# Gated attention's old state from rows of x, in an eight-core decoder layer in float32

## The diff under test

The values of the older rows are no longer made. With X the old rows, K the decayed keys and W the values' weights, the old state K^T (X W) is made as (X^T K)^T W: "rows" chunks bring X by rows (four, 112 of 128 partitions), `keys_by_rows` makes 16 tiles of X^T K, each scaled by g_attn and split into high and low parts, and `values` multiplies them with the values' weights, which are now two own panels (5 and 6) that also give the values of the 70 own rows. The row scale of the norm is squared for the keys of old rows (inv_rms_keys). The units are 20 in place of 28; the order of the early chunks and the places of the cache copies change. In the schedule below the new lines are shown without the old ones.

```diff
-UNITS, UNIT0 = 28, 12
+UNITS, UNIT0 = 20, 4
 
 EARLY = {3: [(0, (0, 1))], 4: [(1, (0, 1))], 5: [(2, (0, 1, 2)), (0, (2,))], 6: [(3, (0, 1, 2)), (1, (2,))]}
 
 EARLY_N = [sum(len(EARLY.get(i, ())) for i in range(h + 1)) for h in range(HEADS)]
-_rest = [(g, kc) for g in range(1, 5) for kc in range(4)]
-AFTER = [[_rest.pop(0) for _ in range(2 if u == 0 or u > 8 else 1)] for u in range(UNIT0)]
+VALUES = (5, 6)
 ORDER = [("own", 0, kc) for kc in range(4)]
-for _u in range(UNITS):
-    ORDER += [("unit", _u, 0)] + [("own", g, kc) for g, kc in (AFTER[_u] if _u < UNIT0 else [])]
+for _u in range(UNIT0):
+    ORDER += [("unit", _u, 0)] + [("own", _u + 1, kc) for kc in range(4)]
+for _kc in range(4):
+    ORDER += [("rows", 0, _kc)] + [("own", g, _kc) for g in VALUES]
+for _u in range(UNIT0, UNITS):
+    ORDER += [("unit", _u, 0)]
     if _u >= UNIT0 and _u % 2 == 0:
         ORDER += [("out", g, kc) for g, kcs in EARLY.get((_u - UNIT0) // 2, ()) for kc in kcs]
 UNIT_C = [ORDER.index(("unit", u, 0)) for u in range(UNITS)]
-OWN_C = [[ORDER.index(("own", g, kc)) for kc in range(4)] for g in range(5)]
+OWN_C = [[ORDER.index(("own", g, kc)) for kc in range(4)] for g in range(7)]
+ROWS_C = [ORDER.index(("rows", 0, kc)) for kc in range(4)]
...
+COPY_AT = UNIT_C[2:4] + [c + i for c in ROWS_C for i in range(2)] + UNIT_C[UNIT0:UNIT0 + 4]
...
     KAO, g = place("gla_k_old", [BLK, NBLK, GH * DK], o_g)
-    VAO, g = place("gla_v_old", [BLK, NBLK, GH * DV], g)
+    KH, g = place("gla_k_high", [BLK, NBLK, GH * DK], g, F32R)
+    KL, g = place("gla_k_low", [BLK, NBLK, GH * DK], g, F32R)
+    o_xk = g
     LAO, g = place("log_decay_old", [BLK, NBLK, GH * DK], g)
     LL, _ = place("log_decay_low", [BLK, NBLK, GH * DK], g - NBLK * GH * DK * 4, F32R)
     EO, g = place("decay_old", [BLK, NBLK, GH * DK], g)
+
+    XKH, r2 = place("x_keys_high", [P, KC, GH * DK], o_xk, F32R)
+    XKL, r2 = place("x_keys_low", [P, KC, GH * DK], r2, F32R)
+    assert r2 <= g
...
-                return A["w_own"][n, kc] if kind == "own" else A["w_out"][kc, n] if kind == "out" else A["w_units"][n]
+                return A["x_rows"][kc] if kind == "rows" else A["w_own"][n, kc] if kind == "own" else A["w_out"][kc, n] if kind == "out" else A["w_units"][n]
...
-            if c in UNIT_C[2:2 + COPIES]:
+            if c in COPY_AT:
                 for kv in range(2):
-                    copy(kv, UNIT_C.index(c) - 2)
+                    copy(kv, COPY_AT.index(c))
...
-        def after(u):
-            for g, kc in AFTER[u]:
+        def keys_by_rows(kc):
+
+            c = ROWS_C[kc]
+            s = PARTS[c][0]
+            for j in range(KC):
+                t = KC * kc + j
+                out = UU[t % 2]
+                if t < 2:
+                    pe.wait_ge(unit_read, 2 * UNIT0 - 1 + t)
+                else:
+                    pe.wait_ge(xkl_done, t - 1)
+                for b in range(NBLK):
+                    if j == 0 and b % 2 == 0:
+                        pe.wait_ge(lo_done, 2 * c + 1 + b // 2)
+                    if t == 0 and b == 0:
+                        pe.wait_ge(kl_done, GH)
+                    w = slice(b * N + j * P, b * N + (j + 1) * P)
+                    pe.matmul(out[:, :], WH[s][0:BLK, w], KH[:, b, :], start=b == 0, stop=False)
+                    pe.matmul(out[:, :], WL[s][0:BLK, w], KH[:, b, :], start=False, stop=False)
+                    ins = pe.matmul(out[:, :], WH[s][0:BLK, w], KL[:, b, :], start=False, stop=b == NBLK - 1)
+                ins.then_inc(xk_done if j < KC - 1 else chunk_done, 1)
+
+        def values(i, kc):
+
+            c = OWN_C[VALUES[i]][kc]
+            s = PARTS[c][0]
+            if kc == 0:
+                pe.wait_ge(own_read, 2 + i)
+            out = OB[i][0:NT, :]
+            for j in range(KC):
+                if j % 2 == 0:
+                    pe.wait_ge(lo_done, 2 * c + 1 + j // 2)
+                k, w = KC * kc + j, slice(j * N, (j + 1) * N)
+                pe.matmul(out, XH[:, k, 0:NT], WH[s][:, w], start=k == 0, stop=False)
+                pe.matmul(out, XH[:, k, 0:NT], WL[s][:, w], start=False, stop=False)
+                pe.matmul(out, XL[:, k, 0:NT], WH[s][:, w], start=False, stop=k == KT - 1)
+            if kc == 0 and i == 0:
+                pe.wait_ge(turn_read, 2 * UNIT0)
+            for j in range(KC):
+                k = KC * kc + j
+                pe.wait_ge(xkl_done, k + 1)
+                for x in range(2):
+                    h, w = 2 * i + x, slice(j * N + x * DV, j * N + (x + 1) * DV)
+                    out, d = TB[i][:, x * DV:(x + 1) * DV], slice(h * DK, (h + 1) * DK)
+                    pe.matmul(out, XKH[:, j, d], WH[s][:, w], start=k == 0 and x == 0, stop=False, skip_group_check=True)
+                    pe.matmul(out, XKH[:, j, d], WL[s][:, w], start=False, stop=False, skip_group_check=True)
+                    ins = pe.matmul(out, XKL[:, j, d], WH[s][:, w], start=False, stop=k == KT - 1, skip_group_check=True)
+            ins.then_inc(chunk_done, 1)
+
+        def own_panel(g):
+            for kc in range(4):
                 own(g, kc)
 
         unit_half(0, 0)
         unit_half(0, 1)
         square_sums()
+        own_panel(1)
         unit_half(1, 0)
         pe.wait_ge(ms_done, 3)
         turn_unit(0)
         gate(0)
         gate(1)
         unit_half(1, 1)
+        own(2, 0)
         gate(2)
         gate(3)
+        own(2, 1)
+        own(2, 2)
+        gate(4)
+        own(2, 3)
         unit_half(2, 0)
         turn_unit(1)
         unit_half(2, 1)
+        own(3, 0)
+        own(3, 1)
+        own(3, 2)
+        own(3, 3)
+        decay_after(0)
+        decay_after(1)
         unit_half(3, 0)
         turn_unit(2)
         decay_after(2)
         decay_after(3)
+        unit_half(3, 1)
+        own(4, 0)
+        turn_unit(3)
+        own(4, 1)
         decay_own(0)
         decay_own(1)
+        own(4, 2)
+        own(4, 3)
+        keys_by_rows(0)
         decay_own(2)
         pe.wait_ge(g_read, 3)
         for h in range(GH):
             ins = pe.matmul(M1[:, 2 * h:2 * h + 2], LAN[:, h * P:(h + 1) * P], GSEL[:, :], start=True, stop=True, skip_group_check=True)
         ins.then_inc(g_done, 1)
+        values(0, 0)
+        values(1, 0)
 
         pe.wait_ge(g_read, 5)
         pe.wait_ge(gp_done, 3)
         turn_rows(M0, EQ, gt_done)
+        keys_by_rows(1)
         turn_rows(M1, EK, gt_done)
+        values(0, 1)
+        values(1, 1)
         pe.wait_ge(gt_read, 1)
         turn_rows(M0, ES, gt_done)
+        keys_by_rows(2)
 
         pe.wait_ge(gt_read, 2)
         for h in range(GH):
             ins = pe.matmul(M1[0:NT, h * NT:(h + 1) * NT], KDT[:, h, :], QDT[:, h, :], start=True, stop=True, skip_group_check=True)
         ins.then_inc(at_done, 1)
+        values(0, 2)
+        values(1, 2)
+        keys_by_rows(3)
+        values(0, 3)
+        values(1, 3)
+
+        unit_half(UNIT0, 0)
...
         for i in range(2):
-            for h in (2 * i, 2 * i + 1):
-                for b in range(NBLK):
-                    ins = pe.matmul(MB[i][:, h % 2 * DV:(h % 2 + 1) * DV], KAO[:, b, h * DK:(h + 1) * DK], VAO[:, b, h * DV:(h + 1) * DV],
-                                    start=b == 0, stop=b == NBLK - 1)
-            ins.then_inc(st_done, 1)
...
+        def keys_high(u):
+
+            act.wait_ge(ke_done, u + 1)
+            k = slice(u * DK, (u + 1) * DK)
+            act.activation(KH[:, :, k], KAO[:, :, k], ACT.Copy).then_inc(kh_done, 1)
+
+        def x_keys_high(t):
+
+            if t % KC < KC - 1:
+                act.wait_ge(xk_done, t - t // KC + 1)
+            else:
+                act.wait_ge(chunk_done, ROWS_C[t // KC] + 1)
+            if t >= KC:
+                act.wait_ge(chunk_done, OWN_C[VALUES[1]][t // KC - 1] + 1)
+            act.activation(XKH[:, t % KC, :], UU[t % 2][:, :], ACT.Copy, scale=GA[:, t:t + 1]).then_inc(xkh_done, 1)
...
+            scale = RNK if u < UNIT0 else RN
+            if u == 0:
+                dve.wait_ge(rnk_done, x + 1)
+            dve.tensor_tensor(KVF[u % 2][:, t], (OB if u == UNITS - 1 else UU)[x][:, 0:t.stop - t.start], scale[:, t], ALU.mult).then_inc(unit_read, 1)
+
+        def values_out(i):
+            dve.wait_ge(chunk_done, OWN_C[VALUES[i]][3] + 1)
+            dve.tensor_scalar(VAN[:, i * N:(i + 1) * N], OB[i][0:NT, :], SM[0:NT, 2:3], None, ALU.mult).then_inc(van_done, 1)
...
-        def old_keys(i):
-
-            dve.wait_ge(l_read, i + 1)
-            dve.wait_ge(turn_read, 8)
-            dve.tensor_tensor(KAO[:, i, :], KAO[:, i, :], EO[:, i, :], ALU.mult).then_inc(ke_done, 1)
+        def old_keys(u):
+
+            dve.wait_ge(l_read, NBLK)
+            dve.wait_ge(turn_read, 2 * u + 2)
+            k = slice(u * DK, (u + 1) * DK)
+            dve.tensor_tensor(KAO[:, :, k], KAO[:, :, k], EO[:, :, k], ALU.mult).then_inc(ke_done, 1)
+
+        def keys_low(u):
+            dve.wait_ge(kh_done, u + 1)
+            k = slice(u * DK, (u + 1) * DK)
```

(164 more changed lines are left out.)

176 lines of the change are left out of this document (68 added, 108 removed).

## What the kernel has to compute

```python
xn = rms_norm(x, g_attn_norm)
proj = xn @ w_in
qa, ka, va, ga, za, qb, kb, vb = jnp.split(proj, ...)
log_a = log_sigmoid(za @ w_gate_up + b_gate) / GLA_TAU
# S_t = diag(a_t) S_(t-1) + k_t^T v_t,  o_t = q_t S_t, over all tokens
o_a, s_a = gla_recurrence(qa * dk ** -0.5, ka, va, log_a, gla_s0)
...
h = x + jnp.concatenate([o_a, o_b], axis=-1) @ w_out
f, conv_new = conv_ffn(rms_norm(h, g_ffn_norm), ...)
```

## Baseline

| | before |
|---|---|
| median of 3 runs | 959.97 us |
| profiled execution, its own time | 960.66 us |
| span of the profiled execution (slowest core) | 958.9 us |
| TensorE busy | 918.4 us (96%) |
| VectorE busy | 595.3 us (62%) |
| ScalarE busy | 536.2 us (56%) |
| data moved by DMA | 240.76 MB |
| chain that ended last | TensorE 75%, DMA 15%, VectorE 6% |

### Its profile

One profiled execution on the slowest core, in us unless ns is written; L12 is line 12 of the kernel. 1 busy time (PEld: TensorE's weight loads), 2 busy tenths in 40 slices (PEclk: granted clock), 3 DMA queues, 4 the chain that ended last, 5 costly groups with the idle time before them and its releaser, 6 DMA issues.

```text
span 958.9 us, 13648 instructions; the slowest of 8 cores (951.7 to 958.9 us)
## 1 busy us (share of the span) xinstructions
PE 918.4 (96%) x5518; PEld 681.4 (71%) x5518; DVE 595.3 (62%) x745; ACT 536.2 (56%) x684; POOL 81.1 (8%) x139
## 2 busy tenths in 40 slices
PE   3899999999999999999999999999999999999995
PEld 2688988989899888888879755565655656654553
DVE  4883734353333343435252479989898989877776
ACT  4845733433323333324242479988888888766565
POOL 2000000000011100100100002111111111000001
PEclk9999999999999999999999999999999999999998
DMA  8979897789996357376576899999999999999993
GB/s 259 285 180 250 202 221 192 172 199 244 201 247 181 93 168 222 116 230 169 165 226 197 229 313 322 295 336 340 335 329 334 338 340 330 334 335 342 337 330 106
DMA packets 34084, 240.76 MB, mean 251 GB/s; under 512 B 5182, under 2 KB 5356, under 8 KB 7832
## 3 DMA queue, kind: packets, MB, share of 16 engines
q1 hardware_dynamic: 30404, 227.81, 79.8%
q0 software_dynamic: 3616, 12.07, 4.4%
HBM read 237.48 MB, written 19.12 MB: 268 GB/s over the span
## 4 chain that ended last, share of the span: by engine, by line
PE 75%; DMA 15%; DVE 6%; ACT 2%; issue 1%; SPq 1%; ACTq 0%; DVEq 0%
DMA w_raw<-in_w_down 12%; PE unit_a L496 5%; PE unit_b L496 5%; PE unit_b L497 5%; PE unit_a L497 5%; PE unit_a L498 5%; PE unit_b L498 5%; PE unit_a L473 4%; PE unit_a L474 4%; PE unit_a L475 4%; DVE w_low L1282 4%; PE unit_b L474 3%; PE unit_b L473 3%; PE unit_b L475 3%; DMA w_raw<-in_w_own 3%; PE own L473 2%
## 5 line engine op out<-in xcount | busy, mean ns | idle before, releaser
L1282 DVE TENSOR_TENSOR w_low<-w_raw,w_high 128x1024 fp32r<-128x1024 f32 (+1 forms) x267 | 439.1, 1680 | 90.1 <-ACT w_high L953 89.8
L953 ACT ACTIVATE w_high<-w_raw 128x1024 fp32r<-128x1024 f32 (+1 forms) x267 | 369.6, 1420 | 216.3 <-PE unit_b L498 134.2
L496 PE MATMUL unit_a<-x_parts,w_high 128*128 128x260 f32 x416 | 119.2, 287 | 1.1 <-DVE w_low L1282 1.1
L496 PE MATMUL unit_b<-x_parts,w_high 128*128 128x258 f32 x416 | 120.1, 289 | 0.0
L497 PE MATMUL unit_b<-x_parts,w_high 128*128 128x258 f32 x416 | 118.1, 284 | 0.0
L497 PE MATMUL unit_a<-x_parts,w_high 128*128 128x260 f32 x416 | 118.1, 284 | 0.0
L498 PE MATMUL unit_a<-x_parts,w_low 128*128 128x260 f32 x416 | 117.5, 282 | 0.0
L498 PE MATMUL unit_b<-x_parts,w_low 128*128 128x258 f32 x416 | 116.8, 281 | 0.0
L1301 DVE TENSOR_TENSOR unit<-unit_b,inv_rms 128x258 f32<-128x258 f32 x27 | 11.5, 426 | 159.5 <-PE unit_b L498 159.4
L496 PEld LDWEIGHTS unit_a<-x_parts,w_high 128*128 128x128 f32 x416 | 78.7, 189 | 6.0 <-issue 4.7
L496 PEld LDWEIGHTS unit_b<-x_parts,w_high 128*128 128x128 f32 x416 | 78.2, 188 | 3.3 <-issue 3.2
(11 more groups left out here) (351 smaller groups left out, 1389.9 us busy)
## 6 DMA issues: line engine op xcount, KB each, us to landing
w_raw<-in_w_up SPq DMA_DIRECT2D x88, 1024.0 KB, 15.1
w_raw<-in_w_down SPq DMA_DIRECT2D x44, 1024.0 KB, 27.6
w_raw<-in_w_units SPq DMA_DIRECT2D x28, 1024.0 KB, 8.9
w_raw<-in_w_own SPq DMA_DIRECT2D x20, 1024.0 KB, 7.5
w_raw<-in_w_out SPq DMA_DIRECT2D x12, 1024.0 KB, 7.2
out_k_moved<-in_cache_k SPq DMA_DIRECT2D x14, 584.0 KB, 12.3
out_v_moved<-in_cache_v SPq DMA_DIRECT2D x14, 584.0 KB, 14.9
x_raw<-in_x_t SPq DMA_DIRECT2D x4, 1036.0 KB, 15.6
```

Source lines behind the costliest of these rows:

```text
L496: pe.matmul(out, WH[s][:, w], XH[:, k, t], start=k == 0, stop=False)
L953: act.activation(WH[part][:, n], RAW[slot][:, n], ACT.Copy).then_inc(hi_done, 2 // len(pieces(c)))
L1282: dve.tensor_tensor(WL[part][:, n], RAW[slot][:, n], WH[part][:, n].bitcast(F32), ALU.subtract).then_inc(lo_done, 2 // len(pieces(c)))
```

## Measured

Change in run time: +1.4%.

The changed kernel takes 975.48 us (median of 10 runs), the kernel before 961.03 us (median of 10) beside it: about 14 us slower, where 10 us faster was forecast. In some executions the cores of one die, or of both, have a lower granted clock and take longer, so the ratios here, 1.0143 with a 95% interval of 1.0119 to 1.0167 for the change, leave these out, and where no execution of the kernel before was free of it, only cores with a mean clock of 0.98 or more are compared. In the profiled execution the span is 970.3 us, against 958.9.

What follows compares the result with a forecast made beforehand. The prediction took TensorE to bound the kernel between about 48 and 290 us, and DMA the last 408 us. From 960 us it took 21 us of TensorE work and added 11 us of waits: 950 us, range 941 to 962.

Steps and rivals of the forecast that it cites:

- TensorE bounds this part before the change: Between about 48 and 290 us TensorE was taken as the bound, busy 47.83 of 48 us at the full clock.
- TensorE has 21 us less to do: In the changed part, 106 us of TensorE work removed and 85 us added, leaving 21 us less.
- Each of eight bursts gives back 1 to 3 us, 11 in all: Waits at eight rows of quickly used weight chunks were put at 1 to 3 us each, 11 us in all.
- The strongest way to end slower: Weights in bursts and copies saturate the DMA; every burst costs 3 us or more, whole 965 us; slower given 0.15.
- little room: Where the change acts, a DMA share of 0.90 was said to leave little room for four more chunks and most copies.
- What follows is unchanged, and the last part is not longer: After the changed part the kernel only moves forward; its last 408 us, DMA-bound at share 0.95, start earlier, not longer.

## Afterwards

### Why the prediction was wrong

The main cause of the 14 us: the change puts the weight chunks that TensorE uses up fastest (own panels, 2.8 us a chunk) in rows of four, called bursts here, and in those a chunk that comes late can't be made up for. The cache copies share the DMA engines with them and make them late. The measure is the stretch from the end of unit 0 to the first scores of the window attention. On the four slow cores of the traced execution (0, 2, 4 and 6) TensorE stood idle in it for 22.5 to 24.4 us, in place of 1.1 to 1.2; with the copies left out it was 7.8 to 9.8 us, and the stretch took 229.6 to 232.0 us in place of 247.7 to 252.0 (234.9 before). Both are needed for the whole loss. With the old mathematics and the old places of the copies, bunching the panels alone made the kernel slower by 1.58% (1.14 to 2.03%). With the bunching kept, moving the copies out of the stretch shortened it by 15 to 23 us on those four cores; the whole kernel was still 1.09% slower than before (0.85 to 1.34%), as the same copies then held up the first values of the window attention by 12 to 15 us. And with no copies at all 7.8 to 9.8 us of idle time are left: that much the bursts cost by themselves, but for the 1.1 to 1.2 us that stood there before.

The forecast, step by step:

- **TensorE bounds this part before the change.** Right: idle 1.1 to 1.2 us of 234.9.
- **TensorE has 21 us less to do (106 removed, 85 added).** Right in kind, too large. Its own prices give 105 removed and 20 us less, since eight turns at 0.55 us are 4.4 and not 5. A chunk of an own panel was priced at 2.58 us, by taking a unit (11.76 us, from a half that followed a pause) and a turn from the time between two turns. Start to start a chunk takes 2.78 us (107.82 to 110.60 us in the two rows below, the first of the chunk and the first behind it), 0.23 us a matmul, a half of a unit 5.83, and a turn 0.46. By those numbers, and 0.227 us for each of the 192 matmuls of x times keys in the runs without waits, 104 us are removed and 89 added: 15 us. An interval that holds several things should be split by the starts in it; what is left over by subtraction collects all the errors. The 192 matmuls of 256 columns came as priced: 24 of them in 2.86 us, 0.12 each.
- **Each of eight bursts gives back 1 to 3 us, 11 in all.** This is the step that failed: on core 6 it was 32 us, 23 of idle time and 9 of slower matmuls (next point). TensorE stood idle for 24.3 us there in place of 1.2, nearly all in four places: 4.7 behind unit 0, where VectorE is busy without a break; 8.8 in the third own panel; 3.1 for the decays; 7.4 in the first rows chunk, behind a chunk of value weights that took 13.8 us to land. The other three rows chunks, each with its two chunks of values, took 22.7 or 22.8 us, as much as with the copies out of the way. The term was an even guess over the bursts, but waits on in-order engines don't add evenly: one chunk that lands 12.6 us after its issue held ScalarE, behind ScalarE waited the gates' softplus and log decays, which took 13.5 us until 123.1 us, and behind those the splits of the next chunks. Moving the gates' work ahead of the chunk cut that burst from 22.9 to 14.2 us, with a wait of 2.4 us left ahead of it.
- **A price that was not in the sum: the clock.** In the pause that began at 116.7 us the granted clock fell from 1.00 to 0.50, that is from 2.4 to 1.2 GHz, and the matmuls that followed took 0.43 us from start to start in place of 0.23 (below). On core 6, 17.1 us lost and 15 us less work make 32 us; 23 are idle time, and the 9 that are left are, by the mean granted clock of 0.89 in the stretch from 104 to 168 us and 0.86 from 168 to 192, mostly this. The 9 us are worked out. That such a price exists is measured: with the old mathematics and the panels bunched, where TensorE has exactly the matmuls of before, the stretch without its idle time took 1.2 to 7.4 us longer than before.
- **The strongest way to end slower: bursts and copies saturate the DMA, every burst costs 3 us or more, 965 us.** Bursts and copies together were the cause, but not by 3 us at every burst: in the stretch from 118 to 124 us, in the largest pause, the DMA moved next to nothing, and most of the loss sits in the two bursts whose chunk came late. Slower had been given a chance of 0.15. A DMA share of 0.90 at full TensorE use was in the rows of before, and it was read as "little room", without a price for the change's own need: each rows chunk with its two chunks of values asks for 2.9 MB, and for 2.3 MB of copies, which are read and written, in some 23 us. There the share was 0.98; without the copies it was 0.38 to 0.41, and the wait of 7.4 us in the first rows chunk was gone.
- **What follows is unchanged, and the last part is not longer.** Right: 273.0 us from scores to up projection in both, and the last stretch 392.1 us in place of 396.6 on core 6. By core 6, then, the outcome is 15 us less work, 32 us lost and 4.5 us less in the last stretch, some 13 us together.

The price of a chunk of an own panel before the change (core 0, TensorE in order of time):

```profile
107.82 0.39 PE L473 MATMUL own<-w_high,x_parts 128*70 128x512 f32 x1
...
110.60 0.30 PE L496 MATMUL unit_a<-x_parts,w_high 128*128 128x260 f32 x1
```

The matmuls of the third panel on core 6 show the clock (TensorE in order of time, after the change):

```profile
125.28 0.70 PE L494 MATMUL own<-w_high,x_parts 128*70 128x512 f32 x1 [8.56 <-DVE w_low L1375]
125.78 0.63 PE L495 MATMUL own<-w_low,x_parts 128*70 128x512 f32 x1
126.20 0.63 PE L496 MATMUL own<-w_high,x_parts 128*70 128x512 f32 x1
...
131.19 0.40 PE L495 MATMUL own<-w_low,x_parts 128*70 128x512 f32 x1
131.42 0.40 PE L496 MATMUL own<-w_high,x_parts 128*70 128x512 f32 x1
```

From one start to the next it is 0.43 us at 126 us and 0.23 us at 131 us. The Trainium skill, "TensorE: Matmul & The Clock Gate", Part 1, section "Wait — 56ns, not 53.3ns?", gives 426.7 ns from start to start for 512 columns at the low clock and 215.7 ns at the high one. By its figures the trace agrees at the low clock; at the high one these matmuls took some 230 ns, and the measurement decides.

What stays open: whether the change can be made faster than the kernel before with all its copies. Without copies the cores ended 3.2 us earlier than the kernel before with them (medians of 948.1 and 951.3 us). With one copy pair at each of the four rows chunks and the rest from unit 8 on they were 2.9 us later (954.2 us), and with all copies from unit 4 on the first values of the window attention came 12 to 15 us late. Also open is why one core of each pair of neighbours is hit and the other much less.

### What to carry to other kernels

Count not only the work that a change takes from the busiest engine, but how fast it then uses up its supply: with a ring of three buffers, chunks that last 2.8 us bridge no transfer of 12 us, while chunks of 11.7 us in between did. A DMA share of 0.9 beside an engine that never waits says nothing of what happens when the same loads come in bursts: here the bunching alone, with the same loads and copies, brought 7 to 16 us of idle time. Look also at what else shares the DMA, and what waits for it in a queue of its own. On an engine that works in order, work that needs no late data belongs ahead of the work that does, and a pause of TensorE can cost more than its length, since behind the longer ones here the matmuls ran for a while at half the clock.

### What the runs showed of the hardware that was not expected

- The two cores of a pair of neighbours parted: with the copies in the bursts, weights of own panels landed in 12.2 to 13.1 us (median, 52 to 284 us) on cores 0, 2, 4 and 6, and in 9.0 to 11.8 us on cores 1, 3, 5 and 7, and the stretch took 247.7 to 252.0 against 235.2 to 240.1 us. Before, the same stretch took 234.9 us on all eight, with landing times of 6.2 to 7.3 us. Without copies the parting was gone (229.6 to 232.0 us). The slow core is not always the even one: in the untraced executions of the changed kernel it was more often the odd one, and in the trace of the old mathematics with bunched panels it was cores 1, 3, 4 and 6, one of each pair. The Trainium skill, "HBM Reference", section "Specifications (TRN2)", says that the two cores of a memory domain share its bandwidth; that fits the pairs, but no run here had one core of a pair idle, and what decides which of the two loses is not shown.
- The clock fell to 0.50 in or just after pauses of 3.74, 8.56 and 6.69 us on core 6, and after the one of 3.07 us the 512-column matmuls took 0.43 us as well. Behind every pause of 3.7 us or more, on all eight cores of that execution, 512-column matmuls took 0.43 us, at once or after up to six at about 0.23. Behind shorter ones it differed: after 1.24 and 1.48 us on core 0 the matmuls kept to 0.23, after 1.59 us on core 5 and 1.85 us on core 7 they went to 0.43.
- Copies from memory to memory load the DMA more than their bytes say: between 192 and 240 us the DMA share was 0.98 with them (core 6) and 0.38 without them (core 0 of the run without copies), 2.6 times as much, while the rate was 224 and 129 GB/s, 1.7 times as much.
